# Score matmuls of a differential attention issued one softmax map at a time instead of interleaved

## What was changed

The matmuls of the scores are the same; their order and their waits differ. Before, each kind of matmul was issued for both maps before the next kind, after one wait for all four exponentials of the head before. Now all four matmuls of map 0 come first, after a wait for the two exponentials of map 0, and then all four of map 1, after a wait for all four exponentials. `da_scores` is raised once for each map, as before.

```diff
-                        if i:
-                            pe.wait_ge(da_exp, 4 * (i - 1) + 4)
-                        S = [bank[6], bank[7]]
-                        rows = [slice(m * DA_DH, (m + 1) * DA_DH) for m in range(2)]
                         for m in range(2):
-                            pe.matmul(S[m][:, 0:P], qT[rows[m], i, 0:P], kT[rows[m], i, 0:P], start=True, stop=False)
-                        for m in range(2):
-                            pe.matmul(S[m][:, P:384], qT[rows[m], i, P:T], kT[rows[m], i, :], start=False, stop=False)
-                        for m in range(2):
-                            pe.matmul(S[m][:, 0:384].rearrange("p (c n) -> p c n", c=3)[:, 0::2, :], diag_bias[:, i, :],
-                                      both, start=False, stop=False)
-                            pe.matmul(S[m][:, P:T], bias[:, i, P:T], ident, start=False, stop=True)\
+                            if i:
+                                pe.wait_ge(da_exp, 4 * (i - 1) + 2 * m + 2)
+                            rows = slice(m * DA_DH, (m + 1) * DA_DH)
+                            S = bank[6 + m]
+                            pe.matmul(S[:, 0:P], qT[rows, i, 0:P], kT[rows, i, 0:P], start=True, stop=False)
+
+                            pe.matmul(S[:, P:384], qT[rows, i, P:T], kT[rows, i, :], start=False, stop=False)
+
+                            pe.matmul(S[:, 0:384].rearrange("p (c n) -> p c n", c=3)[:, 0::2, :], diag_bias[:, i, :], both,
+                                      start=False, stop=False)
+                            pe.matmul(S[:, P:T], bias[:, i, P:T], ident, start=False, stop=True)\
                                 .then_inc(da_scores, 1)
```

## What the kernel has to compute

```python
def block(args):
    qb, n = args
    q_pos = n * DA_QBLOCK + jnp.arange(DA_QBLOCK)
    s = jnp.einsum('bhmqd,bhmkd->bhmqk', qb, k, preferred_element_type=jnp.float32)
    dist = (q_pos[:, None] - key_pos[None, :]).astype(jnp.float32)
    bias = jnp.where(dist >= 0, -slopes[:, None, None] * dist, -jnp.inf)
    p = jax.nn.softmax(s + bias[None, :, None], axis=-1)
    a = p[:, :, 0] - lmbda * p[:, :, 1]
    return jnp.einsum('bhqk,bhkd->bhqd', a.astype(v.dtype), v)
...
o = _rms(o, subln) * (1.0 - lam_init)
return o.reshape(B, T, H * 2 * Dh).astype(xn.dtype) @ w_out
```

## Where the time went without the edit

| what | value |
|---|---|
| median of 3 runs | 1532.52 us (1526.3 to 1532.74) |
| the profiled execution | 1532.74 us, span 1530.8 us |
| TensorE matmul busy | 1479.7 us (97%) |
| TensorE weight load busy | 1206.8 us (79%) |
| VectorE busy | 810.2 us (53%) |
| ScalarE busy | 675.9 us (44%) |
| GpSimd busy | 110.7 us (7%) |
| DMA | 253.15 MB, mean 165 GB/s |
| mean granted clock of TensorE | 0.985 |
| chain that ended last | PE 90%, DVE 4%, ACT 3%, issue 2% |

### Profiler output for the unedited kernel

How to read it: one execution, slowest core, us unless ns; L and a number is a source line. 1 busy time by engine, 2 the same in 40 slices (tenths; PEclk the granted TensorE clock), 3 DMA queues, 4 the chain that set the end, 5 groups by cost and what they waited for, 6 DMA issues and landing times.

```text
span 1530.8 us, 18585 instructions
## 1 busy us (share of the span) xinstructions
PE 1479.7 (97%) x6951; PEld 1206.8 (79%) x6951; DVE 810.2 (53%) x802; ACT 675.9 (44%) x771; POOL 110.7 (7%) x95
## 2 busy tenths in 40 slices
PE   6999999899999999999999999999999898999998
PEld 5888878678888888888887788888877786688887
DVE  4555466655554554555444446445556744465454
ACT  4434455555344354444544444443457442254442
POOL 0000005140000000000001100000011700000000
PEclk9999999999999999999999999999999989799999
DMA  7655655226555565556645355555654101255551
GB/s 249 202 183 191 230 179 200 69 83 202 183 191 189 166 208 180 181 188 199 222 157 193 110 194 177 188 180 182 217 193 136 56 1 55 83 178 180 182 187 72
DMA packets 157301, 253.15 MB, mean 165 GB/s; under 512 B 9744, under 2 KB 101568, under 8 KB 156992
## 3 DMA queue, kind: packets, MB, share of 16 engines
q1 hardware_dynamic: 154416, 247.21, 49.2%
q10 hardware_dynamic: 2832, 5.20, 1.0%
HBM read 251.33 MB, written 1.05 MB: 165 GB/s over the span
## 4 chain that ended last, share of the span: by engine, by line
PE 90%; DVE 4%; ACT 3%; issue 2%; DMA 0%; ACTq 0%; POOL 0%; SPq 0%; DVEq 0%
PE bank L1617 26%; PE bank L1619 26%; PE bank L1618 26%; ACT w_hi L566 1%; DVE w_lo L1113 1%; PE bank L1679 1%; PE bank L1629 1%; PE bank L2115 1%; PE bank L2127 1%; PE bank L2126 0%; ACT room L705 0%; ACT hid L575 0%; DMA x<-in_x 0%; PE bank L1717 0%; PE bank L2021 0%
## 5 line engine op out<-in xcount | busy, mean ns | idle before, releaser
L1113 DVE TENSOR_TENSOR w_lo<-raw,w_hi 128x2048 fp32r<-128x2048 f32 x227 | 519.2, 2292 | 365.5 <-ACT w_hi L566 365.0
L1617 PE MATMUL bank<-w_hi,xT_hi 128*128 128x512 f32 x1360 | 544.3, 400 | 10.6 <-DVE w_lo L1113 7.3
L566 ACT ACTIVATE w_hi<-raw 128x2048 fp32r<-128x2048 f32 x230 | 438.3, 1911 | 229.6 <-PE bank L1619 228.4
L1619 PE MATMUL bank<-w_hi,xT_lo 128*128 128x512 f32 x1360 | 532.7, 392 | 0.0
L1618 PE MATMUL bank<-w_lo,xT_hi 128*128 128x512 f32 x1360 | 532.3, 391 | 0.0
L1617 PEld LDWEIGHTS bank<-w_hi,xT_hi 128*128 128x128 f32 x1360 | 257.0, 189 | 64.9 <-DVE w_lo L1113 6.7
L1619 PEld LDWEIGHTS bank<-w_hi,xT_lo 128*128 128x128 f32 x1360 | 256.6, 189 | 54.8
L1618 PEld LDWEIGHTS bank<-w_lo,xT_hi 128*128 128x128 f32 x1360 | 257.2, 189 | 50.7 <-issue 0.7
L1617 PE MATMUL bank<-w_hi,hT_hi 128*128 128x512 f32 x480 | 190.8, 398 | 1.0 <-DVE hT_lo L1126 1.0
L1619 PE MATMUL bank<-w_hi,hT_lo 128*128 128x512 f32 x480 | 190.4, 397 | 0.0
L1618 PE MATMUL bank<-w_lo,hT_hi 128*128 128x512 f32 x480 | 190.1, 396 | 0.0
(11 more groups left out here) (281 smaller groups left out, 929.5 us busy)
## 6 DMA issues: line engine op xcount, KB each, us to landing
raw<-in_ffn_w_in SPq DMA_DIRECT2D x176, 512.0 KB, 4.8
raw<-in_ffn_w_out SPq DMA_DIRECT2D x88, 512.0 KB, 4.2
raw<-in_w_ff SPq DMA_DIRECT2D x64, 512.0 KB, 4.2
raw<-in_rt_w_in SPq DMA_DIRECT2D x48, 512.0 KB, 4.6
raw<-in_w_in SPq DMA_DIRECT2D x28, 512.0 KB, 4.7
raw<-in_da_w_in SPq DMA_DIRECT2D x24, 512.0 KB, 4.5
raw<-in_rt_w_out SPq DMA_DIRECT2D x16, 512.0 KB, 4.1
raw<-in_da_w_out SPq DMA_DIRECT2D x8, 512.0 KB, 4.4
```

The lines of the kernel that those rows point to most:

```text
L566: act.activation(w_hi[:, n % RING, :], raw[:, n % RING, :], ACT.Copy).then_inc(hi_ready, 1)
L1113: dve.tensor_tensor(w_lo[:, n % RING, :], raw[:, n % RING, :], w_hi[:, n % RING, :].bitcast(F32), ALU.subtract).then_inc(lo_ready, 1)
L1617: pe.matmul(dst, lT_hi, r_hi, start=start, stop=False)
L1619: return pe.matmul(dst, lT_lo, r_hi, start=False, stop=stop)
```

## Measured

Run time went up by 0.76%.

| what | before | after |
|---|---|---|
| median | 1525.81 us (1524.47 to 1532.74, 6 runs) | 1542.03 us (1534.75 to 1544.46, 6 runs) |
| ratio after to before | | 1.0076, 95% interval 1.0049 to 1.0102 |
| the profiled execution, span | 1530.8 us | 1533.9 us |
| mean granted clock of TensorE | 0.985 | 0.983 |

What follows compares the result with a forecast made beforehand. The prediction took a ring of small steps, not the scores, to bound the loop over the heads; 0.9 us gained and 0.3 to 0.8 us lost, net about -0.4 of 1532.5, gave 1532.1 us, 8 times in 10 between 1526.5 and 1535.0.

Steps and rivals of the forecast that it cites:

- Step 3: Scores of each head: no longer interleaved, the wide instructions lose their overlap between maps, costing 0.3 to 0.4 us more a head.
- Step 4: Before the product with V: the added cost is mostly hidden, as TensorE idles 0.41 us there even at a crowded head.
- Step 5: All eight heads: lost overlap lies on the path, 8 x 0.4 = 3.2 us, for about 1536 us, still within half a per cent.
- Step 1: Loop over heads: bounded by small steps, not scores; exponentials wait 17.4 us for maxima, product with V 7.0 us for the copy.
- Step 2: Head 1: map 0 starts after two exponentials, so maxima begin up to 0.9 us sooner; at later heads worth 0.

## Review

### Why the prediction was wrong

**The main cause.** The change puts the 128-row biases of map 0 between the 64-row products of the two maps. That ends the overlap of the maps and adds a change of row size, so a head's scores take 2.78 us of TensorE at the full clock instead of 1.73, and TensorE becomes the limit of the loop. In the changed kernel TensorE then stays at 1.2 GHz from about 287 to 311 us, where everything it does takes twice as long: 23.9 us at the lower level in the loop against 6.8 before. The attention ended 8.8 us later. With the changed order and the full clock, which came with twenty added full-row matmuls in the first four heads, it ended at 338.7 us instead of 346.5, and the kernel took 1.0001 times the kernel before (0.9980 to 1.0022). The longer scores by themselves cost about 3 us: with the same five full-row matmuls added at every head to both orders, the clock at 1.00 in both loops, the changed order ended the attention 2.6 us later (342.8 instead of 340.2). That leaves about 6 of the 8.8 us to the clock. The times of all executions say the same without a trace. The 23 of the changed kernel average 1539.2 us at a mean granted clock of 0.979, the 68 of the kernel before 1529.4 us at 0.985. Lines with one slope through both sets give 10 us for each 0.01 of the clock, and 3.7 us for the change at the same clock, an estimate from these executions. So about two thirds of the loss is paid through the clock. The prediction failed in two steps: it made the cost of the order too small and hid it in slack that was not there (steps 3 and 4), and it held the clock fixed (step 5).

**Step 1, what bounds the loop.** "A ring of small steps and not the scores": right for the kernel before, where TensorE waited 7.0 us for the copy of the mix. It did not last through the change. TensorE waited 2.6 us there, and VectorE waited 8.1 us for the scores instead of 1.6.

**Step 2, the gain of the weaker wait: up to 0.9 us at head 1, nothing later.** Nothing came of it: with the split wait alone the kernel took 1.0000 times the kernel before (0.9974 to 1.0027). VectorE's wait of 0.9 us at head 1 was itself of the half clock, which the kernel before had from 280.8 to 284.2 us. In two kernels whose clock was full there, the maxima of head 1 began 5.76 us after the first score matmul of head 0 with the single wait (products map by map, all biases after them) and 5.75 us after it with the split wait.

**Step 3, the cost of the order: 0.3 to 0.4 us a head.** Too small by a factor of about three: it is 1.05 us (2.78 less 1.73). The wide products of both maps apart were priced at 0.88 us and took 0.86. But I took it that only they overlapped. The row said more: four narrow and four wide instructions, 0.85 us in all for both maps, and the changed kernel needs 0.84 us for one map. The narrow products had overlapped in full too: 0.42 us for both maps before, 0.83 us after. The other term left out is the bias behind a change of row size, which takes 0.32 us and not 0.12 and which the change adds once more for each head (0.2 us). The block of scores also lasted 1.73 us and not 1.53, which was counted to the next weight load. The reason I gave, that interleaving makes the overlap, was wrong as well. With the four products issued map by map and both biases after them, the overlap stays and the kernel takes 0.9995 times the kernel before (0.9968 to 1.0023). Full-row matmuls between the maps end it. The Trainium skill says both things, in TensorEngine Tiling (Array Packing), Key Properties: tiles load and multiply independently of each other, and a change of the tiling mode drains TensorE. The traces agree: 0.85 us for both maps together, and 0.32 against 0.12 us for the first bias behind the products.

**Step 4, mostly hidden in TensorE's slack.** The 0.41 us of slack at a crowded head was read from the weight loads. The matmul side did not idle there, and it has no wait between 310 and 320 us:

```profile
315.32 0.49 PE L1836 MATMUL bank<-room 128*128 128x128 f32 x2
```

The slack lay elsewhere, most of it in the early heads. In the changed kernel TensorE waited 2.6 us for the copy of the mix instead of 7.0, and with the full clock in both orders 2.6 us of the order's cost came through. The kernel before with 1.12 us of full-row matmuls that nobody reads added at each head took 1.0008 times as long (0.9984 to 1.0031), but its mean granted clock was higher as well (0.988 against 0.985); at the same clock that work cost an estimated 5.9 us.

**Step 5, the strongest way to the other side: 3.2 us.** The lost overlap on the path at all eight heads, 8 x 0.4 us. Its size is near the 3 us that the longer scores cost without the clock, by luck: 1.05 us a head, in part hidden, in place of 0.4 us in full. It left out the clock. The kernel before already ran at half clock in this loop (6.8 us of it, in two stretches, at the first scores after TensorE had idled 2.1 us for the exponentials and at the product with V after it had idled 2.2 us for the copy of the mix). What takes one microsecond of TensorE at the full clock takes about two at that level (the scores of a head 2.78 and 5.03 us), and whether the stretch lasts is not a given: the same loop spent none to 34 us there over the kernels of this study. The prediction took durations at the full clock and treated the clock as fixed, and a range that ended at 1535.0 us had no place for it. The Trainium skill, in TensorE: Matmul & The Clock Gate, Part 1, states that the throttled state is the default and that activity releases it. The runs agree in direction: with more full-row work in the loop (the changed kernel with five added matmuls at every head) the granted clock was 1.00 throughout, and the attention ended 3.7 us sooner than without them. Busy time alone does not tell it: from 292 to 308 us the matmul side of the changed kernel was busy 15.4 of 16 us, and the clock stayed at 0.50.

**The base.** The prediction started from a median of 1532.5 us; six runs of the kernel before gave 1525.8. The lowest and highest of before (1524.5 and 1532.7) stand 10.3 and 11.7 us under those of after (1534.8 and 1544.5), so the whole distribution moved, by about the 8.8 us that the attention lost or a little more. The rest varies with the clock in other stages, in both kernels.

**What stays open.** What held the clock at half for 24 to 34 us in the changed order is not settled. In both traces of that order it came back 4 to 5 us after the 512-column output products had joined the loop (in the changed kernel L1617 from 306.3 us, clock back at about 311 us). They are not needed for that: in the kernel before it was back at 294.4 us, before the first of them. It is not that matmuls use half of the rows: about 0.9 us of added 64-row products for each head in the kernel before left the clock at 1.00 in the profiled execution and cost 0.3% (0.04 to 0.56%). A single profiled execution stands behind each clock reading of the loop. The mean clocks of the whole executions agree with them: none of the 23 of the changed kernel is above 0.984, while the kernel before reaches 0.991 and the changed kernel with the twenty added matmuls 0.992.

### What to carry to other kernels

Put the products that use different halves of the rows next to each other, in any order, and the full-row matmuls before or after all of them: a full-row matmul between them cost 1.05 us of TensorE time for each pair here. When a change adds TensorE time in a stage where the engine often waits, read the granted clock of that stage before pricing it, and price the added time at both levels. To learn whether the clock carries a loss, add full-row matmuls that nobody reads: if the kernel gets faster by doing more, it does. What the change costs without the clock is then read from both kernels with the same added work (2.6 us here), and not from the ratio of the padded kernel alone.

### What the runs showed of the hardware that was not expected

Two 64-row streams on different halves of the array run beside each other even when one map's wide product stands ahead of the other map's narrow one in program order: all eight instructions take 0.86 us, the same as interleaved. And more work made the kernel faster: 20 added full-row matmuls took the changed kernel from 1.0076 to 1.0001 of the kernel before, while the half-clock time of the loop went from 23.9 us to none.
